# One run of value products per step and a turned column of 1/sum in the window attention; full-height block 0 in the stick-breaking attention

### Which function is being tuned?

```python
def window_attention(q, k, v, k_ctx, v_ctx, sink):     # 16 heads of 64, 4 key heads
    # one softmax over [sink, 256 context keys, latent keys within +-128], in blocks of 128 queries
    s_win = jnp.where(valid, jnp.einsum('bqkgd,bjkd->bkgqj', qb, kb) * scale, NEG_INF)
    s_ctx = jnp.einsum('bqkgd,bjkd->bkgqj', qb, k_ctx) * scale
    p = sink_softmax(jnp.concatenate([s_ctx, s_win], axis=-1), sink_b)
    return jnp.einsum('bkgqj,bjkd->bqkgd', p, jnp.concatenate([v_ctx, vb], axis=1))

def stick_breaking_attention(q, k, v):                 # 16 heads of 64, 528 positions
    zlog = jnp.einsum('bqhd,bkhd->bhqk', qi, kp) * scale
    log_beta = jax.nn.log_sigmoid(zlog)
    log_keep = jnp.where(valid, log_beta - zlog, 0.0)
    after = lax.cumsum(log_keep, axis=3, reverse=True) - log_keep
    w = jnp.where(valid, jnp.exp(log_beta + after), 0.0)
    return jnp.einsum('bhqk,bkhd->bqhd', w, vp)
```

### What does the change do?

In the first attention, all value products of a step are issued together, in the place of the former second part; the first part's place, behind the sums' rows, is left empty. The sums' rows become a transposition. 1/sum is taken of two columns only and spread over 128 columns by a maximum of the two columns with themselves. ScalarE's order becomes exponential, copy, copy, exponential; VectorE takes the reciprocals and the gate ahead of `copy_last`, and between the two maxima.

In the last attention, two memsets fill the tile 0 of `v_sb` and of `sb_wT` with zeros once, and all products that read tile 0 then read 128 rows in place of 16. The output of unit 0 moves two steps back, to stand directly ahead of the output of unit 2, on TensorE and on VectorE.

```diff
+        def sb_out_now(u):
+            v = u % len(SBU)
+            return {0: (), 2: (u - 2, u)}.get(v, (u,) if v % 2 == 0 else ())
...
             for st in range(NS + 1):
-                for par in range(2):
-                    if st >= 1:
-                        copy_turned(2 * st - 2 + par)
-                    if st < NS:
-                        exp_scores(2 * st + par)
+                if st < NS:
+                    exp_scores(2 * st)
+                if st >= 1:
+                    copy_turned(2 * st - 2)
+                    copy_turned(2 * st - 1)
+                if st < NS:
+                    exp_scores(2 * st + 1)
...
-                nc.vector.reciprocal(recip[:, slot, :].rearrange("p (a d) -> p a d", a=2),
-                                     sm[:, slot, 4:6].unsqueeze(2).to_broadcast([P, 2, HEAD])).then_inc(s["recips"], 1)
+                steps(nc.vector.reciprocal(sm[:, slot, 6:8], sm[:, slot, 4:6]))
+                steps.wait()
+                both = sm[:, slot, 6:8].unsqueeze(2).to_broadcast([P, 2, HEAD])
+                nc.vector.tensor_tensor(recip[:, slot, :].rearrange("p (a d) -> p a d", a=2), both, both, ALU.max)                  .then_inc(s["recips"], 1)
...
             for st in range(NS + 3):
-                for par in range(2):
-                    if st < NS:
-                        most_negative(2 * st + par)
-                    if 1 <= st <= NS:
-                        copy_last(2 * st - 2 + par)
+                if st < NS:
+                    most_negative(2 * st)
                 if 1 <= st <= NS:
                     reciprocals(st - 1)
                 if st >= 3:
                     gate(st - 3)
+                if 1 <= st <= NS:
+                    copy_last(2 * st - 2)
+                if st < NS:
+                    most_negative(2 * st + 1)
+                if 1 <= st <= NS:
+                    copy_last(2 * st - 1)
...
-                    if sb_live(i, u - SB_SKEW) and sb_outputs(u - SB_SKEW):
+                    for w in sb_out_now(u - SB_SKEW) if sb_live(i, u - SB_SKEW) else ():
...
+            steps(nc.vector.memset(v_sb[:, :, 0, :], 0.0))
+            steps(nc.vector.memset(sb_wT[:, :, 0, :], 0.0))
             sb_start(0, 0)
...
-                mm(att_rows(st), recip[:, st % 4, :], ident[:, :], start=True, stop=True).then_inc(s["att_rows"], 1)
+                nc.tensor.transpose(att_rows(st), recip[:, st % 4, :], ident[:, :]).then_inc(s["att_rows"], 1)
...
-                for b in (range(2) if part == 0 else range(2, last + 1)):
+                for b in range(last + 1):
...
                 if st >= 3:
-                    values(st - 3, 1)
+                    values(st - 3)
...
                     sum_rows(st - 2)
-                    values(st - 2, 0)
...
-                    if sb_live(i, u - 2) and sb_outputs(u - 2):
+                    for w in sb_out_now(u - 2) if sb_live(i, u - 2) else ():
...
-                                ins = mm(o[h, 0:META], v_sb[0:META, m % 2, 0, h],
-                                         sb_wT[0:META, buf, 0, 32 * half:32 * half + META], start=True, stop=True)
+                                ins = mm(o[h, 0:META], v_sb[:, m % 2, 0, h],
+                                         sb_wT[:, buf, 0, 32 * half:32 * half + META], start=True, stop=True)
...
-                                    ins = mm(o[h, 0:P], v_sb[0:n, m % 2, t, h], sb_wT[0:n, wb, t, 0:nq],
+                                    ins = mm(o[h, 0:P], v_sb[:, m % 2, t, h], sb_wT[:, wb, t, 0:nq],
                                              start=(t == 0), stop=(t == blk))
```

More of the change, by code:

```diff
@@ L2090, in sb_iteration @@
                           .then_inc(s["op_ready"], 1)
-                    if sb_live(i, u - SB_SKEW) and sb_outputs(u - SB_SKEW):
-                        m, par, blk, nq, q0, nk, buf = sb_unit(u - SB_SKEW)
+                    for w in sb_out_now(u - SB_SKEW) if sb_live(i, u - SB_SKEW) else ():
+                        m, par, blk, nq, q0, nk, buf = sb_unit(w)
                         n = P if blk else META
-                        h = sb_out(u - SB_SKEW)
+                        h = sb_out(w)
                         dve.wait_ge(s["sb_o"], 2 * NT * i + h + 1)
-                        o = sb_bank(u - SB_SKEW)[:, 0:n].unsqueeze(1)
+                        o = sb_bank(w)[:, 0:n].unsqueeze(1)
                         nc.vector.tensor_copy(ysb[:, bass.ds(2 * i + m, 1), q0:q0 + n], o).then_inc(s["sb_y"], 1)
@@ L2609, in sum_rows, with values @@
                     pe.wait_ge(s["att_gate"], st - 1)
-                mm(att_rows(st), recip[:, st % 4, :], ident[:, :], start=True, stop=True).then_inc(s["att_rows"], 1)
-            def values(st, part):
+                nc.tensor.transpose(att_rows(st), recip[:, st % 4, :], ident[:, :]).then_inc(s["att_rows"], 1)
+            def values(st):
                 g, c2, n = STEPS[st]
@@ L2617, in values @@
                 last = len(tiles) - 1
[L2618 to L2622, removed]
+                pe.wait_ge(s["att_in"], 3 * g + 2)
+                pe.wait_ge(s["p_copied"], 2 * st + 2)
+                if att_lasts(2 * st + 2):
                     pe.wait_ge(s["p_last"], att_lasts(2 * st + 2))
-                for b in (range(2) if part == 0 else range(2, last + 1)):
+                for b in range(last + 1):
                     for par in range(2):
@@ L2900, in sb_iteration @@
                         mix_early(early + MIX_STEP // 2, MIX_STEP // 2)
-                    if sb_live(i, u - 2) and sb_outputs(u - 2):
-                        m, par, blk, nq, q0, nk, buf = sb_unit(u - 2)
-                        o = sb_bank(u - 2)
-                        pe.wait_ge(s["sb_wc"], SBN * i + u - 1)
+                    for w in sb_out_now(u - 2) if sb_live(i, u - 2) else ():
+                        m, par, blk, nq, q0, nk, buf = sb_unit(w)
+                        o = sb_bank(w)
+                        pe.wait_ge(s["sb_wc"], SBN * i + w + 1)
                         if blk == 0:
@@ L2912, in sb_iteration @@
                                 h = slice(HEAD * half, HEAD * half + HEAD)
-                                ins = mm(o[h, 0:META], v_sb[0:META, m % 2, 0, h],
-                                         sb_wT[0:META, buf, 0, 32 * half:32 * half + META], start=True, stop=True)
+                                ins = mm(o[h, 0:META], v_sb[:, m % 2, 0, h],
+                                         sb_wT[:, buf, 0, 32 * half:32 * half + META], start=True, stop=True)
                         else:
                             for t in range(blk + 1):
-                                n = META if t == 0 else P
                                 for half in range(2):
```

### Where does the old version spend its time?

How to read it: one execution, slowest core, us unless ns; L and a number is a source line. 1 busy time by engine, 2 the same in 40 slices (tenths; PEclk the granted TensorE clock), 3 DMA queues, 4 the chain that set the end, 5 groups by cost and what they waited for, 6 DMA issues and landing times.

```text
span 1649.2 us, 28963 instructions
## 1 busy us (share of the span) xinstructions
PE 1568.3 (95%) x10660; PEld 1357.3 (82%) x10660; DVE 1042.8 (63%) x1557; ACT 515.2 (31%) x1099; POOL 898.7 (54%) x838
## 2 busy tenths in 40 slices
PE   6999999999999999999988999998997999999997
PEld 4888867888888888988987878887996899898885
DVE  4599846479648877886768877774335666654001
ACT  4411012130246653333345555554114111011101
POOL 1455531566773418673427743443572777777774
PEclk9999999999999999999999999999998999999999
DMA  9346322222200003322111111111230333333322
GB/s 316 119 142 203 128 71 64 90 83 84 77 26 2 27 1 90 83 79 56 42 36 52 42 50 52 38 52 52 65 91 26 90 100 90 89 93 107 93 87 91
DMA packets 208568, 131.08 MB, mean 79 GB/s; under 512 B 5294, under 2 KB 194254, under 8 KB 208350
## 3 DMA queue, kind: packets, MB, share of 16 engines
q1 hardware_dynamic: 208478, 129.82, 26.5%
HBM read 127.71 MB, written 2.10 MB: 79 GB/s over the span
## 4 chain that ended last, share of the span: by engine, by line
PE 84%; DVE 9%; ACT 3%; issue 2%; DMA 1%; SPq 0%; DVEq 0%; ACTq 0%
PE ps L2279 21%; PE ps L2280 21%; PE ps L2282 20%; PE ps L2600 2%; PE ps L2626 2%; PE ps L2921 2%; DVE sb_sum L2107 2%; PE ps L2587 1%; DVE op_lo L1503 1%; DMA ada_first<-in_ada_w 1%; PE ps L2896 1%; PE ps L2578 1%; PE ps L2828 1%; PE ps L2485 1%; DVE hp L1492 1%
## 5 line engine op out<-in xcount | busy, mean ns | idle before, releaser
L749 POOL TENSOR_SCALAR w_hi<-raw 128x512 fp32r<-128x512 f32 x370 | 278.1, 752 | 645.6 <-PE ps L2282 231.9
L751 POOL TENSOR_TENSOR w_lo<-raw,w_hi 128x512 fp32r<-128x512 f32 x370 | 527.4, 1425 | 30.9
L2279 PE MATMUL ps<-xn_hi,w_hi 128*128 128x264 f32 (+1 forms) x800 | 236.5, 315 | 12.6 <-ACT xbc L1198 4.7
L2279 PE MATMUL ps<-op_hi,w_hi 128*128 128x512 f32 x608 | 215.5, 354 | 1.9 <-DVE op_lo L1503 1.8
L2280 PE MATMUL ps<-xn_lo,w_hi 128*128 128x264 f32 (+1 forms) x800 | 214.4, 288 | 0.0
L2280 PE MATMUL ps<-op_lo,w_hi 128*128 128x512 f32 x608 | 204.9, 354 | 0.0
L2282 PE MATMUL ps<-op_hi,w_lo 128*128 128x512 f32 x608 | 177.9, 352 | 0.0
L2279 PEld LDWEIGHTS ps<-xn_hi,w_hi 128*128 128x128 f32 x800 | 153.5, 192 | 26.6 <-issue 13.2
L2279 PE MATMUL ps<-u_hi,w_hi 128*128 128x258 f32 (+1 forms) x528 | 162.9, 322 | 5.7 <-DVE u_lo L2166 5.4
L2282 PE MATMUL ps<-xn_hi,w_lo 128*128 128x264 f32 (+1 forms) x800 | 163.9, 287 | 0.0
L2280 PE MATMUL ps<-u_lo,w_hi 128*128 128x258 f32 (+1 forms) x528 | 162.6, 321 | 0.0
(11 more groups left out here) (444 smaller groups left out, 3173.5 us busy)
## 6 DMA issues: line engine op xcount, KB each, us to landing
raw<-in_w_in SPq DMA_DIRECT2D x45, 512.0 KB, 3.8
raw<-in_w_up SPq DMA_DIRECT2D x44, 512.0 KB, 3.8
ada_ring<-in_ada_w SPq DMA_DIRECT2D x14, 1024.0 KB, 5.2
raw<-in_w_in_ab SPq DMA_DIRECT2D x20, 512.0 KB, 5.7
raw<-in_w_in_c SPq DMA_DIRECT2D x20, 512.0 KB, 3.8
ada_first<-in_ada_w SPq DMA_DIRECT2D x4, 2048.0 KB, 16.5
raw<-in_w_out SPq DMA_DIRECT2D x16, 512.0 KB, 3.6
raw<-in_w_down SPq DMA_DIRECT2D x16, 512.0 KB, 3.6
```

Source lines behind the costliest of these rows:

```text
L749: steps(nc.gpsimd.tensor_scalar(hi, r, 1.0, 0.0, ALU.mult, ALU.add))
L751: nc.gpsimd.tensor_tensor(lo, r, hi.bitcast(F32), ALU.subtract)\
L2279: mm(o[:, 512 * b:512 * b + n], w_h[:, k, :], hi[:, k0 + k, c0:c0 + n], start=a, stop=False)
```

### How long did it take before?

| | |
|---|---|
| median of three runs | 1652.19 us |
| profiled execution, its own time | 1650.98 us |
| its span, first to last instruction | 1649.2 us |
| mean granted TensorE clock | 0.983 |
| TensorE products busy | 1568.3 us, 95% of the span |
| VectorE busy | 1042.8 us, 63% |
| ScalarE busy | 515.2 us, 31% |
| GpSimd busy | 898.7 us, 54% |

### Did it help?

The kernel needs nearly the same time, 0.49% less.

The changed kernel takes 1646.28 us (median of 6 runs, 1644.55 to 1649.12) against 1652.6 for the kernel before (6 runs, 1650.07 to 1657.26): ratio 0.9951, 95% interval 0.9937 to 0.9965. By the ratio that is about 8 us faster; the two medians lie 6.3 us apart. The forecast was 1640 with a range of 1632 to 1647: the sign and the range held, but of the 12 us of gain a third did not come by the ratio, and half by the medians.

What follows compares the result with a forecast made beforehand. TensorE was taken to bound both attentions. From 1650.98 us, 5.5 (13.1 - 6.1 - 1.5) in the first and 6.5 (3.4 + 3.3 - 0.15) in the last gave 1639.0; expected median 1640, range 1632 to 1647.

Steps and rivals of the forecast that it cites:

- TensorE's saving of 0.41 a step: First attention: merging value runs saves 0.30 us, transposing the sums' rows 0.11; 13.1 us in 32 steps.
- The second turn waits for the copy, 0.25 in short steps: First attention: TensorE waits for ScalarE's first-head copy, 0.25 us in two steps of four, 0.03 otherwise; part of 6.1 given back.
- Start-up 1.5: First attention: the first two steps lack value products, so TensorE idles for one exponential and one copy, about 1.5 us.
- VectorE "costed at nothing": First attention: VectorE gains 0.4 to 0.7 us a step but is off the chain, so no time was counted.
- Rows of block 0, 0.15 a run: Last attention: 128 rows instead of 16 save 0.15 us in each of 22 block outputs, 3.3 in all.
- the Trainium skill's rule on loads: Last attention: load time goes by columns, not rows; by itself this removes the 3.3 us expected from taller products.
- rows without cost: Last attention rival: 16-row products cost nothing extra, so the 3.3 us are absent; 1643.5 us, chance 0.13.
- moves with TensorE: Last attention: VectorE's stretch of some 6 us per pair begins when block 3's output is done, so it shifts with TensorE.
- Unit 0's output, 3.4: Last attention: moving this output off its place on the chain saves 0.43 us at eight pairs, 3.4 in all.
- Copies hidden: First attention rival: ScalarE hides its copies, nothing is given back, 19.6 us saved in all; 1632.5 us, chance 0.14.
- most given back: First attention rival: copies stand behind exponentials every step, losing nearly all the gain; 1645, up to 1651 us, chance 0.15.
- slower: First attention rival: the second turn's wait grows past 0.61 us a step; 0.75 would give 1656.5 us; chance 0.08.

Runs made afterwards that it cites:

- half copies: Changed kernel with each ScalarE copy covering 256 of 512 turned columns, values reading the first two tiles twice (work left out); 1639.16 us.
- the reduction: Changed kernel with 1/sum spread by a one-input reduction over an axis of length one instead of the maximum; 1642.36 us, ratio 0.992.
- the short subtraction: Changed kernel with GpSimd's subtraction in the weights' split covering 128 of 512 columns from the last attention on (work left out); 1634.28 us.

### Why was the prediction right, and where it missed?

- *TensorE's saving of 0.41 a step.* Right. The transposition gave 0.11 by itself, and with half copies the group falls by 1.43 of the 1.64 that it would lose if nothing waited.
- *The second turn waits for the copy, 0.25 in short steps.* Right in mechanism and nearly in size: 0.24 at 540.68, 0.10 from copy to turn, 0.70 of a group freed by the shorter copy for 0.76 forecast. The undisturbed step is 4.00, as written; against the 3.96 that the sum gave, it costs 1.2 us over eight groups.
- *Start-up 1.5.* The first two steps take 9.55 for 8.82, where the saving alone would have made them 8.0: 1.55 given back, the size that was forecast. That it is one exponential and one copy is not shown: the two steps take no less with half copies (9.52) or with the reduction (9.54 to 9.97 in three runs). They also seem to go with the clock, whose granted mean in the first 13 us of the attention is 0.74 before and after; in the one run with 0.87 (the short subtraction) they take 9.06.
- *VectorE "costed at nothing".* This is the step that failed. The operation's size was right (0.28 from the nearest row, 0.291 measured) and that VectorE has room was right; that GpSimd can hold up an operation of VectorE with two inputs in SBUF was not seen. The trace of before could not show it for the maximum, since the reciprocal is not affected, but it did hold scans of 1.25 that took 1.9 to 2.1 beside GpSimd, and the subtraction for `op_lo` of 0.68 that took 1.11. Price: 2.0 us in late steps, 0.9 behind the new maximum and 1.1 behind `op_lo`. With the reduction in the maximum's place all of it came back, 1.7 in the whole stage, since the start-up was longer in that run.
- *Rows of block 0, 0.15 a run.* The cost per run was right: the runs of 12, 16 and 20 became 0.146 shorter, so the longer products are free and the change of height was what cost; the weight loads take 132 to 138 ns, for the 127 to 137 of the earlier trace rows. Of the Trainium skill's rule on loads (TensorE: Matmul & The Clock Gate, LDWEIGHTS (loading the stationary operand)) that is what the trace bears out; the rival built on it, rows without cost, falls. Wrong was that all the shortened runs reach the end, 2.24 us from the first run of 16 on for the 3.3 of the sum: VectorE's stretch "moves with TensorE" holds only while none of its instructions waits for a third engine. Block 3's part, 1.05 us, went into the scan's wait; 1.5 with what lies beside it.
- *Unit 0's output, 3.4.* Right in kind, a little less in size: 2.7 measured from the first run of 16 on, over seven of the eight pairs, 0.36 a pair for 0.43.
- *The rivals.* "Copies hidden" is out by the 0.24, "most given back" by 16.00 a group (the total of 1646 lies near its 1645, but for another reason), "slower" by the ratio.

The forecast stages sum to -12.0, the measured ones to -8.1. Of the 3.9 that are missing, some 3 are one cause in two places: VectorE's operations with two inputs in SBUF stand and wait for GpSimd. That the range held is in part luck: it was drawn for ScalarE's queue and for the rows, not for this wait.

### What carries over to other kernels?

Before an operation is put on VectorE, look at what GpSimd does at that time and at the operation's inputs: beside GpSimd, a reduction of 0.286 us was worth more than a copy of 0.228 or a maximum of 0.292 that may take 1.7. In a profile this wait is no idle time; it shows as one operation of fixed shape with a median of 293 ns and a maximum of 1718, and the proof is that the end stands at a fixed distance behind another engine's. Look at the operations that were there already, too: a stage that runs faster meets GpSimd at other moments, and `op_lo`, which the change had not touched, cost 1.1 us to the new maximum's 0.9. And a saving ahead of an operation that waits for a third engine is not a saving.

### What did the runs show of the hardware?

- The wait covers the rest of GpSimd's current operation: a 128-column maximum then ends 0.136 to 0.152 us after it, a copy 0.081 to 0.088, VectorE's subtraction of 512 columns (`op_lo`) 0.55, a scan of 528 columns 1.11 (alone 0.29, 0.23, 0.68 and 1.25). In all four, what is left at GpSimd's end is 0.13 to 0.15 us less than the operation takes alone.
- GpSimd waits for VectorE in the same way: a piece of 128 columns that starts during a scan takes 1.28 to 1.47 in place of 0.46. VectorE gets in between two operations of GpSimd; with four pieces in place of one operation of 1.28 the scan went from about 2.0 to 1.25, six times out of seven because it came first.
- A 128-row product costs no more than one of 16 rows, and each run that mixes both heights 0.146 us more.
